# Moving three quarters of the first tile's expert queries in between its first slots

## The chip, the cores and the metric

The kernel runs on one core of a Trainium2 chip. The metric is the device time of one execution in microseconds (us). TensorE multiplies matrices into PSUM, VectorE and ScalarE do the elementwise work, GpSimd issues the gathers, SyncE issues the other loads and stores; the traces call them PE, DVE, ACT, POOL and SP. All their DMAs run on the core's 16 DMA engines.

## The reference

One decoder layer is computed for 512 prompt tokens with 16 learned meta tokens ahead of them, and for 64 sample tokens. Each token goes through a combined projection, differential attention and a gated delta rule, an output projection, and then a product-key expert mixer, whose core is:

```python
def block(xb):
    q = (xb @ wq).reshape(-1, HP, 2, DPK // 2)
    s = jnp.einsum('thcd,hcnd->thcn', q, keys).astype(jnp.float32)
    s1, i1 = lax.top_k(s[:, :, 0], PEER_TOPK)
    s2, i2 = lax.top_k(s[:, :, 1], PEER_TOPK)
    cand = (s1[..., :, None] + s2[..., None, :]).reshape(-1, HP, PEER_TOPK * PEER_TOPK)
    sc, ci = lax.top_k(cand, PEER_TOPK)
    e = jnp.take_along_axis(i1, ci // PEER_TOPK, axis=-1) * NK + jnp.take_along_axis(i2, ci % PEER_TOPK, axis=-1)
    gate = jax.nn.softmax(sc, axis=-1)
    h = jnp.einsum('td,thkd->thk', xb, u[e]).astype(jnp.float32)
    w = (gate * jax.nn.gelu(h, approximate=False)).astype(xb.dtype)
    return jnp.einsum('thk,thkd->td', w, v[e])
```

There are 8 heads (HP) with 16 experts each (PEER_TOPK), so each token reads 128 of 16384 experts. An expert has a row u and a row v of 1024 float32 numbers, which lie side by side in one table.

## The kernel before

The tokens are four prompt tiles of 128 (t = 0 to 3) and a last tile of 64 sample tokens, whose experts are split over two halves of the partitions. The part ahead of the slots projects all tiles, does the sample attention, the delta rule of the last tile and of prompt tile 0, the attention of prompt tile 0 and its output projection. Then comes one long loop over 576 slots: slot m takes expert number n of each token of tile t. For each slot

- POOL gathers 128 rows of 8 KB (1 MB) into one of 8 buffers (`uv`, RING = 8), at line 977; it needs the expert numbers `eidx` of the slot's head, and that slot m - 8 has been used (`s_vd` of PE, or `s_va` where DVE added it);
- DVE multiplies the u half with the normed tokens and sums (line 1797), ACT makes gelu and weight (lines 1356 and 1360) and, for a slot that PE adds, a diagonal matrix (line 1367, one of 4 buffers);
- PE adds the v half with two matrix products of 512 columns into PSUM (line 2228), banks 0 and 1, over all slots of the tile. For some slots (`added_here`, line 647) DVE adds the v half to `hres` instead (line 1770), with no diagonal and no work for PE.

The rest of a layer (the next tile's delta rule, attention, output projection, queries and choice of experts) stands between these slots. Every engine has its own program, in which the order is written out by due times: each piece of work is a stream that yields its due time in slots, and ahead of slot m an engine first runs all steps that are due: PE up to m + 1.3 (SUM), ACT up to m + 0.4 (WEIGH), DVE up to m, POOL up to m - 8 + 1.5. An engine waits only where its program waits for a semaphore.

For the first tile the queries come in four groups g = 0 to 3, each for two heads (`queries`, line 2180): four steps of 8 products each with the weights of the group (`L2195`), then the products with the keys, the scores (`L2205`). ACT copies queries (line 1320) and scores (line 1328) (`query_copy`). Before, all are due ahead of slot 0 (`route_at(0, ...)` is -54 + 1.05 k). The weights of groups 2 and 3 are loaded by SP into the places of the first two (`route_loads`, parts 4 and 5, line 786), when the scores of groups 0 and 1 are done (`s_s2p`). The expert numbers are chosen by DVE (`choose`): for the first tile head 0 alone, head 1 alone, and then the pairs 2-3, 4-5 and 6-7. Head h has slots 16 h to 16 h + 15. Before, these pairs are due from slot 1.5, 15.5 and 29.5 on, and each takes about 14 slots. The delta rule of tile 1 (`gdn(2)`, 36 steps and its output) is due from slot 11.5 on at 0.85 slots a step, and uses the PSUM banks 4 to 7 that the queries use too; the attention of tile 1 is due from slot 50 on and waits for the output of that delta rule.

## Time and profile before

| | us |
|---|---|
| median of 3 runs | 2042.04 (2041.55 to 2044.48) |
| the profiled execution: its own time | 2041.71 |
| the profiled execution: span of the trace | 2039.9 |

| engine | busy us, share of the span |
|---|---|
| PE | 1684.6 (83%) |
| DVE | 1350.9 (66%) |
| ACT | 795.9 (39%) |
| POOL | 770.7 (38%) |

The loads of the DMA engines and the time at which each engine reaches a slot are read from the rows further down. The first gather is issued at 485.6 us of the span, the slots then run to the end. 1.8 us lie around the span.

### The profile page before, as it was taken

To read this page: it belongs to the slowest core of one execution; us is meant where nothing else is said; L and a number is where in the kernel's file an instruction comes from. 1 tells how busy PE (TensorE), PEld (TensorE's weight loads), DVE (VectorE), ACT (ScalarE), POOL (GpSimd) and SP (SyncE) were. 2 spreads that over 40 slices of the span, in tenths; PEclk is the share of its full clock that TensorE was granted. 3 is DMA by queue.
4 is the path that set the end of the run, shared out by engine and by line. 5 is a ranking of instruction groups with operands and counts; after the bars stand their busy time and mean duration, and the time that the engine had idled before them with its cause. 6 is when DMAs were issued, how large, how long until landed. Compare 5 with 4: busy or idle time off the path is not lost.

```text
span 2039.9 us, 20195 instructions
## 1 busy us (share of the span) xinstructions
PE 1684.6 (83%) x6163; PEld 849.3 (42%) x6163; DVE 1350.9 (66%) x3035; ACT 795.9 (39%) x2359; POOL 770.7 (38%) x670
## 2 busy tenths in 40 slices
PE   7898899988998878889787888977897657866877
PEld 2334364547453344445334444533463223532211
DVE  1344514345898666887766788775698977679544
ACT  1334312222546433563543346362344433333432
POOL 2211100111444433435454353633444555554442
PEclk9998899999999988999999899998999788987999
DMA  9999623138999999999999999999999999999997
GB/s 345 369 370 369 215 79 114 47 119 330 395 423 413 428 427 428 426 420 410 427 415 429 426 426 403 420 425 394 425 427 427 427 427 427 427 427 427 427 428 314
DMA packets 137301, 759.68 MB, mean 372 GB/s; under 512 B 15295, under 2 KB 24399, under 8 KB 60760
## 3 DMA queue, kind: packets, MB, share of 16 engines
q0 software_dynamic: 88448, 622.22, 73.5%
q1 hardware_dynamic: 44112, 124.93, 16.4%
q10 hardware_dynamic: 4632, 11.23, 1.4%
q8 instruction: 49, 0.80, 0.1%
q14 instruction: 60, 0.49, 0.1%
HBM read 742.35 MB, written 16.26 MB: 372 GB/s over the span
## 4 chain that ended last, share of the span: by engine, by line
PE 34%; DMA 34%; DVE 17%; ACT 7%; issue 5%; POOL 3%; SPq 0%; ACTq 0%; DVEq 0%; POOLq 0%
DMA sb_uv<-in_peer_uv,sb_eidx 29%; PE bank L2228 14%; DVE sb_uv L1797 7%; PE bank L1818 7%; PE bank L2195 3%; DVE sb_hres L1770 2%; POOL sb_uv L977 2%; DMA sb_hres<-pre_conv 2%; ACT sb_diag L1367 1%; PE bank L2137 1%; DMA sb_w<-in_w_sections 1%; DMA sb_zone<-in_w_route 1%; PE bank L1932 1%; ACT sb_ew L1360 1%; PE bank L1944 1%
## 5 line engine op out<-in xcount | busy, mean ns | idle before, releaser
L2228 PE MATMUL bank<-sb_uv,sb_diag 128*128 128x512 f32 (+1 forms) x1812 | 926.3, 647 | 274.8 <-ACT sb_diag L1367 265.0
L977 POOL DMA_INDIRECT sb_uv<-in_peer_uv,sb_eidx x576 | 689.3, 1197 | 845.7 <-PE bank L2228 647.7
L1797 DVE CUSTOM_DVE_ANT_0 sb_uv<-sb_uv,sb_xn 128x1024 f32<-128x1024 f32 x576 | 699.6, 1220 | 295.5 <-DMA sb_uv<-in_peer_uv,sb_eidx 292.9
L2228 PEld LDWEIGHTS bank<-sb_uv,sb_diag 128*128 128x128 f32 (+1 forms) x1812 | 325.5, 195 | 756.2 <-ACT sb_diag L1367 441.8
L1356 ACT ACTIVATE sb_gel<-sb_h 128x1 f32<-128x1 f32 x576 | 116.2, 202 | 769.4 <-DVE sb_h L1797 767.0
L1818 PE MATMUL bank<-sb_w,sb_xnT 128*128 128x512 f32 (+1 forms) x560 | 267.3, 619 | 16.8 <-DVE sb_xnT L1385 8.3
L1367 ACT ACTIVATE sb_diag<-sb_stay,sb_ew 128x128 f32<-128x128 f32 (+1 forms) x453 | 178.4, 394 | 45.3 <-PE bank L2228 3.4
L1360 ACT ACTIVATE sb_ew<-sb_gel,sb_gate 128x1 f32<-128x1 f32 x576 | 169.7, 295 | 20.1 <-ACT sb_gel L1356 0.4
L1770 DVE SCALAR_TENSOR_TENSOR sb_hres<-sb_uv,sb_ew,sb_hres 128x1024 f32<-128x1024 f32 x123 | 157.5, 1281 | 4.1 <-ACT sb_ew L1360 4.1
L1818 PEld LDWEIGHTS bank<-sb_w,sb_xnT 128*128 128x128 f32 (+1 forms) x560 | 98.3, 187 | 139.7 <-issue 118.3
L2195 PEld LDWEIGHTS bank<-sb_rT,sb_zone 128*128 128x128 f32 x1024 | 124.1, 195 | 20.9 <-issue 20.1
L2195 PE MATMUL bank<-sb_rT,sb_zone 128*128 128x128 f32 x1024 | 125.6, 279 | 2.5 <-issue 1.8
L901 POOL TENSOR_TENSOR sb_rstd<-sb_ms,sb_minus_half 128x8 f32<-128x8 f32 (+1 forms) x10 | 16.4, 1642 | 113.2 <-DVE sb_ms L1472 113.2
L1797 DVE DVE_READ_ACCUMULATOR2_ANT sb_h<- 128x1 f32 x576 | 46.9, 81 | 0.0
L1356 ACT ACT_TABLE_LOAD x33 | 42.3, 1283 | 0.6
L1444 DVE TENSOR_TENSOR sb_xin<-sb_xin,sb_taps 128x2048 f32<-128x2048 f32 (+1 forms) x8 | 18.3, 2288 | 33.9 <-DMA sb_xin<-pre_conv 33.9
L1701 DVE FIND_INDEX8 sb_tix<-sb_top,sb_score 128x8 uint32<-128x128 f32 x144 | 38.4, 283 | 0.0
L1444 DVE TENSOR_TENSOR sb_hres<-sb_hres,sb_taps 128x2048 f32<-128x2048 f32 (+1 forms) x7 | 16.0, 2292 | 30.2 <-DMA sb_hres<-pre_conv 30.2
L1697 DVE MAX8 sb_top<-sb_score 128x8 f32<-128x128 f32 x144 | 31.4, 278 | 7.0 <-ACT sb_score L1328 6.9
L2137 PE MATMUL bank<-sb_mix_kept,sb_rT 128*128 128x512 f32 x64 | 31.3, 626 | 4.4 <-ACT sb_rT L1283 3.6
L1536 DVE TENSOR_TENSOR sb_X<-sb_X,bank 128x256 f32<-128x256 f32 (+1 forms) x36 | 14.7, 407 | 30.4 <-PE bank L1944 28.8
L2195 PEld LDWEIGHTS bank<-sb_rT,sb_held 128*128 128x128 f32 x256 | 31.9, 197 | 6.8 <-issue 6.8
(352 smaller groups left out, 1610.9 us busy)
## 6 DMA issues: line engine op xcount, KB each, us to landing
sb_zone<-in_w_route SPq DMA_DIRECT2D x14, 2304.0 KB, 12.2
sb_w<-in_w_sections SPq DMA_DIRECT2D x40, 512.0 KB, 8.9
sb_uv<-in_peer_uv,sb_eidx POOLq DMA_INDIRECT x576, 14.0
sb_sS<-in_cache_kT SPq DMA_DIRECT2D x32, 256.0 KB, 8.4
sb_zone<-in_cache_kT SPq DMA_DIRECT2D x32, 256.0 KB, 7.3
sb_held<-in_cache_v SPq DMA_DIRECT2D x32, 256.0 KB, 9.2
sb_zone<-in_cache_v SPq DMA_DIRECT2D x32, 256.0 KB, 9.5
sb_hres<-pre_conv POOLq DMA_DIRECT2D x6, 1024.0 KB, 8.9
```

Source lines behind the costliest of these rows:

```text
L977: nc.gpsimd.indirect_dma_start(uv[:, m % RING, :], None, i["peer_uv"], bass.IndirectOffsetOnAxis(ap=eidx[:, t % 2, n:n + 1], axis=0)).then ...
L1356: nc.scalar.activation(G["gel"][:, at], G["h"][:, at], ACT.Gelu).then_inc(s_dg, 1)
L1360: nc.scalar.activation(G["ew"][:, at], G["gel"][:, at], ACT.Copy, scale=gate[:, t % 2, n:n + 1]).then_inc(s_dg, 1)
L1367: nc.scalar.activation(G["diag"][:, d % DIAGS, 0:cols], eye, ACT.Copy, scale=G["ew"][:, at]).then_inc(s_dg, 1)
L1444: count.done(nc.vector.tensor_tensor(x, x, cw[0:rows], ALU.mult), s_conv)
L1701: n_used = count.inc(nc.vector.max_index(tix[:, q, k:k + 8], top[:, q, k:k + 8], sets[q]), s_cut if k and q == quads[-1] else s_tk)
L1770: nc.vector.scalar_tensor_tensor(hres[:, t % 2, :], uv[:, m % RING, D:2 * D], G["ew"][:, m % 8:m % 8 + 1], hres[:, t % 2, :], ALU.mult, AL ...
L1797: nc.vector.tensor_tensor_reduce(out=uv[:, m % RING, 0:D], in0=uv[:, m % RING, 0:D], in1=xn2[:, t % 2, :], scale=1.0, scalar=0.0, op0=ALU. ...
L1818: ins = nc.tensor.matmul(bank[b][0:rows, :], lhsT=xT(t)[:, kk, :], rhs=F["w"][:, piece % PIECES, kk % 2, :], start=kk == 0, stop=kk == KC - 1)
L2137: ins = nc.tensor.matmul(bank[6 + half][:, :], lhsT=R["rT"][:, k, :], rhs=mixer_row(n, half, k), start=k == 0, stop=k == KC - 1)
L2195: ins = nc.tensor.matmul(bank[6 + j % 2][:, 128 * s:128 * s + 128], lhsT=weights_part(n, g + 2)[:, k, 128 * s:128 * s + 128], rhs=R["rT"][ ...
L2228: ins = nc.tensor.matmul(bank[half][0:rows, :], lhsT=G["diag"][:, d % DIAGS, 0:rows], rhs=uv[:, m % RING, D + 512 * half:D + 512 * half + ...
```

## The change

Groups 1 to 3 of the first tile's queries get due times between slots 0.6 and 13.2 (`query_at`) in place of -31 to -4.7, on PE and on ACT. DVE adds the first three slots of tile 0 to `hres`, so that PE's sum for this tile starts at slot 3. As one added slot now follows another, the second waits for the first. The choices of the pairs 2-3, 4-5 and 6-7 are due 3.7 slots later (5.2, 19.2, 33.2), and the delta rule of tile 1 is due 3.5 slots later (15). What is computed is the same.

```diff
@@ -210,7 +210,7 @@
 def gdn_at(u, k):
-    return SLOTS * (u - 2) + 11.5 + 0.85 * k
+    return SLOTS * (u - 2) + (15 if u == 2 else 11.5) + 0.85 * k
@@ -242,10 +242,18 @@
+def query_at(n, g, k):
+    if n == 0 and g:
+        return (0.6, 5.0, 9.4)[g - 1] + 0.42 * (k - 14)
+    return route_at(n, k + 8 * g)
+
 def choose_at(n, heads, k):
     if n == 0 and len(heads) == 1:
         return -30 + 15 * heads[0] + k
-    return SLOTS * (n - 1) + (101 if n < PT else 108) + (14 if n == 0 or n == PT else 11.5) * (heads[0] // 2) + (14.5 if n == 0 else 0) + k
+    if n == 0:
+        return 5.2 + 14 * (heads[0] // 2 - 1) + k
+    return SLOTS * (n - 1) + (101 if n < PT else 108) + (14 if n == PT else 11.5) * (heads[0] // 2) + k
@@ -646,6 +654,8 @@
         def added_here(m):
             t, n = ALL[m]
+            if t == 0 and n < 3:
+                return True
             return t < PT and n % 5 in (1, 4) and (t + 1 == PT or 33 <= n < 50 or 62 <= n < 105)
@@ -1312,13 +1322,13 @@
                 def query_copy(n, g):
-                    yield route_at(n, 21 + 8 * j)
+                    yield query_at(n, j, 21)
...
-                    yield route_at(n, 23 + 8 * j)
+                    yield query_at(n, j, 23)
@@ -1767,6 +1777,8 @@
                     dve.wait_ge(s_dg, weight_steps(m) + 2)
+                    if m and added_here(m - 1):
+                        dve.wait_ge(s_va, added_before(m))
@@ -2182,7 +2194,7 @@
                     for s in range(4):
-                        yield route_at(n, 14 + 8 * j + 2 * s)
+                        yield query_at(n, j, 14 + 2 * s)
@@ -2195,7 +2207,7 @@
-                    yield route_at(n, 22 + 8 * j)
+                    yield query_at(n, j, 22)
@@ -2226,7 +2238,7 @@
-                                               start=n == 0, stop=n == slots(t) - 1)
+                                               start=not n or not t and n == 3, stop=n == slots(t) - 1)
```

## Rows read from the trace of the kernel before

**Rows 1.** The page, its 40 slices of 51 us: DMA busy tenths and rate.
```profile
DMA  9999623138999999999999999999999999999997
GB/s 345 369 370 369 215 79 114 47 119 330 395 423 413 428 427 428 426 420 410 427 415 429 426 426 403 420 425 394 425 427 427 427 427 427 427 427 427 427 428 314
```

**Rows 2.** Stretches of 20 us: length, busy time of PE, PEld, DVE, ACT, POOL, clock, DMA.
```profile
500.00:520.00 20.00, 16.11 (x66) 9.61 (x65) 15.75 (x61) 9.19 (x28) 4.79 (x5) 0.91 0.87 353
...
540.00:560.00 20.00, 17.18 (x61) 8.80 (x60) 19.71 (x69) 9.36 (x27) 7.61 (x7) 1.00 1.01 426
...
600.00:620.00 20.00, 16.82 (x72) 8.51 (x72) 19.63 (x47) 8.94 (x22) 8.38 (x7) 1.00 0.98 388
```

**Rows 3.** Stretches of 2 us around the first gathers, same columns.
```profile
484.00:486.00 2.00, 2.00 (x20) 2.00 (x19) 1.21 (x7) 0.79 (x2) 0.39 (x1) 1.00 0.44 92
486.00:488.00 2.00, 2.00 (x20) 2.00 (x19) 1.93 (x13) 0.00 (x0) 1.65 (x2) 1.00 0.78 276
...
510.00:512.00 2.00, 2.00 (x4) 0.89 (x3) 1.85 (x11) 1.60 (x7) 0.00 (x0) 0.50 0.82 348
512.00:514.00 2.00, 2.00 (x6) 0.82 (x5) 1.33 (x5) 0.79 (x3) 0.99 (x1) 1.00 0.09 37
514.00:516.00 2.00, 2.00 (x6) 0.89 (x5) 1.94 (x8) 0.93 (x4) 1.38 (x1) 1.00 0.80 193
```

**Rows 4.** Timeline of POOL: the gathers of slots 0, 7, 8 and 46.
```profile
485.61 1.09 POOL L977 DMA_INDIRECT sb_uv<-in_peer_uv,sb_eidx  x1 [18.33 <-DVE sb_eidx L1754]
...
494.48 0.94 POOL L977 DMA_INDIRECT sb_uv<-in_peer_uv,sb_eidx  x1 [0.30 <-issue]
512.66 0.99 POOL L977 DMA_INDIRECT sb_uv<-in_peer_uv,sb_eidx  x1 [17.23 <-PE bank L2228]
...
609.25 1.85 POOL L977 DMA_INDIRECT sb_uv<-in_peer_uv,sb_eidx  x1 [4.54 <-PE bank L2228]
```

**Rows 5.** Timeline of PE: queries 1 and 3, scores, slots 0-10, transposes, slots 17-18.
```profile
475.46 7.31 PE L2195 MATMUL bank<-sb_rT,sb_zone 128*128 128x128 f32 x64
...
494.80 9.04 PE L2195 MATMUL bank<-sb_rT,sb_zone 128*128 128x128 f32 x64 [0.65 <-DMA sb_zone<-in_w_route]
504.53 1.16 PE L2205 MATMUL bank<-sb_zone,sb_q2T 128*128 128x128 f32 x8 [0.69 <-ACT sb_q2T L1320]
508.89 20.66 PE L2228 MATMUL bank<-sb_uv,sb_diag 128*128 128x512 f32 x44 [3.21 <-ACT sb_gel L1356]
...
532.89 0.60 PE L1901 MATMUL bank<-sb_stay,sb_held 128*128 128x128 f32 x4
...
551.74 3.60 PE L2228 MATMUL bank<-sb_uv,sb_diag 128*128 128x512 f32 x8
```

**Rows 6.** The chain of work that ended last: load of group 3's weights, from its issue.
```profile
484.64 10.12 DMA sb_zone<-in_w_route
```

**Rows 7.** Timeline of ACT: the last queries and scores copied, then slot 0's gelu.
```profile
503.88 0.60 ACT L1320 ACTIVATE sb_q2T<-bank 128x512 f32<-128x512 f32 x1 [8.90 <-PE bank L2195]
505.72 0.69 ACT L1328 ACTIVATE sb_score<-bank,sb_rstd 128x512 f32<-128x512 f32 x1 [1.25 <-PE bank L2205]
506.43 1.28 ACT L1356 ACT_TABLE_LOAD   x1
```

**Rows 8.** Timeline of DVE: reads of slots 0, 1, 8, 22 and 38, and one added slot.
```profile
496.10 1.23 DVE L1797 CUSTOM_DVE_ANT_0 sb_uv<-sb_uv,sb_xn 128x1024 f32<-128x1024 f32 x1 [0.51 <-DMA sb_uv<-in_peer_uv,sb_eidx]
...
499.45 1.23 DVE L1797 CUSTOM_DVE_ANT_0 sb_uv<-sb_uv,sb_xn 128x1024 f32<-128x1024 f32 x1 [2.12 <-DMA sb_uv<-in_peer_uv,sb_eidx]
...
518.50 1.23 DVE L1797 CUSTOM_DVE_ANT_0 sb_uv<-sb_uv,sb_xn 128x1024 f32<-128x1024 f32 x1 [2.25 <-DMA sb_uv<-in_peer_uv,sb_eidx]
...
559.97 1.20 DVE L1797 CUSTOM_DVE_ANT_0 sb_uv<-sb_uv,sb_xn 128x1024 f32<-128x1024 f32 x1
...
594.97 1.28 DVE L1770 SCALAR_TENSOR_TENSOR sb_hres<-sb_uv,sb_ew,sb_hres 128x1024 f32<-128x1024 f32 x1
...
602.69 1.21 DVE L1797 CUSTOM_DVE_ANT_0 sb_uv<-sb_uv,sb_xn 128x1024 f32<-128x1024 f32 x1
```

## The prediction, made before the changed kernel ran

> **What bounds the kernel now.** I read the page's slices first: from the 11th slice on the DMA engines are nine tenths busy or more, at 395 to 433 GB/s with 427 as the level they hold [rows 1]. So from about 500 us to the end the kernel is a stream of gathers, 1 MB each, one per 1049 KB / 427 GB/s = 2.46 us. An edit can only move the end by changing when this stream starts, what else it carries, and where it has holes. The chain of waits names DMA, PE and DVE in turn, because the ring of 8 buffers ties them; I use it for single links only.
>
> Then I looked for the holes near the change. At its start: group 0's choice releases gather 0 at 485.61, gathers 1 to 7 follow by 494.48, and gather 8 is issued only at 512.66, after POOL waited 17.23 us for PE [rows 4]. In the stretches of 2 us the rate falls to 348, 37 and 193 GB/s from 510 to 516 [rows 3]: (79 + 390 + 234) x 2 / 427 = **3.3 us** of hole. Its cause is read on PE and ACT. Group 3's queries wait for their weights, which take 10.12 us from issue [rows 6], run from 494.80 for 9.04 us, and the scores follow at 504.53 [rows 5]; ACT stands in its own program until the scores are copied at 505.72, loads gelu's table (1.28 us) and only then weighs slot 0 [rows 7], which DVE had read at 496.10 [rows 8]. PE starts slot 0 at 508.89 [rows 5]. The next hole is in 600 to 620, 388 GB/s, (427 - 388) x 20 / 427 = **1.8 us** [rows 2]; there DVE is busy 19.63 of 20 us and gather 46 waits 4.54 us for PE, which follows DVE [rows 4, 8]. DVE is as full in 540 to 560 (19.71) [rows 2].
>
> **The change part by part.** *Ahead of the slots.* The chain to gather 0 (group 0, its scores, head 0's choice) is untouched: 485.61 stays. Nothing paces PE in slots 0 to 2, since DVE adds them and PE's loop waits for nothing there; so group 1's queries still start right behind group 0's scores at 475.46 and take 7.31 us, as now [rows 5]. Group 1's scores stand on PE ahead of slot 3 (3.96 is under 4.3) and wait for ACT's copy of the queries, which stands ahead of slot 4 there (3.54 is over 3.4). PE then idles from about 482.8 to 505.
>
> *The load of group 3's weights* (2304 KB, 5.5 us at 427 GB/s) waits for group 1's scores. SP has no other due load behind it in this stretch. Now it is issued at 484.64 [rows 6] and moves (92 x 2 + 276 x 2) GB/s us = 0.74 MB in 484 to 488 [rows 3], before gathers can use the engines: gather 8, issued into an idle DMA at 512.66, brings traffic back at about 515.1 and is read at 518.50 [rows 3, 4, 8], so issue to traffic is 2.4 us and gather 0's traffic starts at 488.0. Later, these bytes compete with gathers: **+1.7 us**.
>
> *The first slots.* Without that load in front, gather 0 lands 518.50 - 512.66 = 5.8 us after issue, at 491.5 instead of 496, but DVE is choosing head 1 until 495.6 and takes it at once (it waited 0.51 us for it before [rows 8]). Slots 0 and 1 are read by 498, ACT loads the table and has slot 0's weight near 498.8 (1.28 + 0.5 us behind the read), DVE adds slot 0 in 1.28 us [rows 8], and gather 8 is issued near **500** instead of 512.66, gathers 9 and 10 near 502.5 and 505. The three additions cost DVE 3.8 us, hidden in its waits for DMA (2.12 and 2.25 us before slots 1 and 8 alone [rows 8]). Traffic of gathers 0 to 7 lasts until about 507.7, so the hole is filled: **-3.3 us**. Slot 3's weight is made near 504.5; then ACT copies group 1's queries (0.60), PE makes the scores, ACT copies them (0.69) and PE adds slot 3. PE comes from 22 us of idleness, and after 3.21 us of it at 508.89 it ran at half clock to 512 [rows 3, 5]; I take 1 us more for the scores and 1 us for slot 3, which ends near 509.6.
>
> *PE between slots 4 and 15.* This is the disputed term. From 509.6 PE has 8 query steps of 7.31 / 4 = 1.83 us, two scores of 1.16 and slots at 3.60 / 2, less their overlap, 1.75 us [rows 5]. A slot with one step is 3.6 us against 2.46 of the gathers, so the lead of the ring is eaten: slot 7 ends at 523.9, slot 8 with scores 526.9, slot 9 with two steps 532.3, slot 12 542.4, slot 14 547.7 and slot 15 551.3 (the last two with the delta rule's first steps; one group of four transposes is 0.60 [rows 5], four such at most 2.4). Without a hole slot m lands at 488.0 + 5.5 + 2.46 (m + 1) + 2.3 (from end of traffic, 511.7, to slot 7's read, 514.0), and for no hole gather m + 8 has to be out 4.7 us before slot m + 7 lands. Slot 12 frees gather 20 at 542.7, wanted at 540.3: 2.4 us late; slot 15 frees gather 23 at 551.6, wanted at 547.7: 3.9. The bounds are 0 (ring and three additions cover it all) and 5. I take the part between these two: **+3.0 us**.
>
> *The delta rule and the choices 3.5 slots later.* DVE's work per slot beside the reads is (19.71 - 7 x 1.2) / 7 = 1.6 us in 540 to 560, when it reads slots 15 to 21 (22 is read at 559.97) [rows 2, 8]; 3.6 slots later means some 5.8 us more left for slots 22 to 50. Against that slot 22, which DVE read at 559.97, now lands near 556.5 and is read then, 3.5 us earlier. DVE is thus 2 us later by slot 50, but at the point that matters, slot 38 now (read 602.69, gather 46 out at 609.25 [rows 4, 8]) and slot 42 afterwards, it has 4 gathers' time (9.8 us) for 8 us of its own. The second hole closes or returns: between -1.8 and +2. I take **-1.8 us**, as slot 42 comes 2 us inside its bound. The attention of tile 1 stays at slot 50, 0.3 slots behind the delta rule's output; PE waits for that output, and slot 50's product queues behind it, but slot 49 is one that DVE adds, so this costs nothing unless DVE is late.
>
> Sum: +1.7 - 3.3 + 3.0 - 1.8 = -0.4, or **-0.5 us** with 0.1 for DVE's earlier slot 0. Against the profiled execution, 2041.71, that is 2041.2; the median is 0.33 above it, so 2041.5. About 0.2% (4.1 us) is what a measurement of this kernel can tell from no change, and the forecast is far inside it.
>
> **A rule beside the rows.** The load of group 3's weights will share the engines with gathers 7 to 11. The row has 10.12 us for 2304 KB while gathers ran [rows 6], twice the 5.5 us that the bytes need alone. The Trainium skill (DMA: Bandwidth & Descriptors, Queues, rings and completion order) says that a DMA engine alternates between queues packet by packet. By that rule the load takes about half of the traffic and lands near 518, ahead of its use at slot 9; if queues were served one after the other instead, gathers 8 and 9 would land 5.5 us later, with the same sum, as DVE waits there anyway.
>
> **The rivals.** *A, both holes go and PE keeps up.* For it: a ring of 8 buffers with three slots freed early; against it: 3.6 us a slot on PE. It gives -3.3 - 1.8, with the start's +1.7 or nothing: 2036.6 to 2038.9. Chance 0.24.
> *B, PE becomes the bound (slower).* Place: slots 4 to 15 on PE. Each us by which slot 15 ends after 551.3 is a us more. From 555 on (0.3 us more in each of the steps, scores and slots there) the kernel is over 0.2% slower; twice that gives +7. Nothing in the rows shows such waits, but ACT must stand for PE's step twice there. 2044 to 2049, chance 0.16.
> *C, the second hole returns*, wider, as the choices, the additions from slot 33 and the attention meet: -0.4 + 1.8 + 2 = 2045. Chance 0.10.
> *D, PE stays at the lower clock in slots 3 to 13.* In 500 to 520, with 3.2 us of idleness, the mean clock was 0.91 [rows 2]. If PE ran its 34 us there at half, it would cost 34 us less what the ring hides, some 25: 2066. PE has no pause there by the count above, which speaks against it. The Trainium skill (TensorE: Matmul & The Clock Gate, What's actually happening) says that the low clock is the default and activity lifts it, so that the long idleness ahead speaks against this change; rows show the price of one such start only. Chance 0.02.
> *E, the edit doesn't do what it says:* gather 8 waits as before, because the scores of group 1 come late and ACT stands for them; +1.7 alone, 2043.7. Chance 0.03.
>
> **How the numbers follow.** Forecast 0.45, A 0.24, B 0.16, C 0.10, D 0.02, E 0.03. Faster by over 0.2% (below 2038.0) needs most of A: 0.17. Slower by over 0.2% (above 2046.1) is most of B's upper part, some of C, and D: 0.12. The same: 0.71. The range leaves out 2 in 10 at most: 2037.3 to 2045.8.
>
> **What would show it.** Right: gather 8 near 500, no stretch below 400 GB/s in 506 to 520, the load of group 3's weights issued near 507.5, PE idle from 483 to 505, PE full from 507 to 545 with DVE waiting for DMA, some 3 us of missing traffic between 530 and 556, and 600 to 640 near 427 GB/s. Wrong: a rate of 427 right through 530 to 556 (A), more than 5 us missing there (B), a hole above 2 us in 610 to 660 (C), or a clock below 0.9 in 520 to 545 (D).

## The result, and the profile after

The change is slower: 2048.29 us against 2043.1 us (medians of 10 runs each; 2045.12 to 2052.22 against 2036.28 to 2046.22), a ratio of 1.0027 with the 95% interval 1.0014 to 1.0039. The forecast was 2041.5 and its range ended at 2045.8. The profiled execution took 2048.91 us, span 2047.1, both 7.2 us more than before; the medians differ by 5.2. The code has moved down by 10 to 12 lines in this part: slot products are at L2240, query steps at L2207, scores at L2217, DVE's reads at L1809, its additions at L1782, gathers at L987.

The slices of the page, to be laid beside [rows 1]:

```profile
DMA  9999623137999999999999999999999999999997
GB/s 345 370 381 354 217 73 113 47 142 313 408 404 373 426 428 428 426 426 413 427 414 427 427 426 403 419 425 380 428 426 422 419 427 426 427 428 426 428 426 325
```

The 11th to 13th slices, from 512 to 665 us, read 408, 404, 373 where before they read 395, 423, 413: the loss is in the 12th and 13th, between the reads of slots 22 and 64. The stretches there, with the columns of [rows 2, 3] (length; busy time of PE, PEld, DVE, ACT, POOL; clock; DMA share; GB/s). First two more of the kernel before:

```profile
480.00:500.00 20.00, 17.43 (x137) 16.86 (x137) 13.70 (x64) 3.87 (x8) 7.68 (x8) 0.91 0.86 349
...
620.00:640.00 20.00, 15.22 (x34) 6.17 (x35) 17.31 (x29) 10.53 (x36) 10.47 (x9) 0.83 1.01 422
```

and those of the change:

```profile
480.00:500.00 20.00, 1.73 (x16) 1.54 (x14) 17.15 (x65) 4.46 (x11) 9.34 (x9) 0.59 0.76 300
...
484.00:486.00 2.00, 0.00 (x0) 0.00 (x0) 1.85 (x13) 0.01 (x1) 1.12 (x2) 0.50 0.00 0
486.00:488.00 2.00, 0.00 (x0) 0.00 (x0) 1.90 (x12) 0.00 (x0) 1.70 (x2) 0.50 0.80 213
500.00:520.00 20.00, 17.64 (x89) 12.72 (x90) 12.98 (x38) 5.44 (x17) 6.87 (x6) 0.81 1.01 428
...
540.00:560.00 20.00, 17.47 (x71) 9.93 (x70) 15.01 (x33) 15.82 (x39) 7.74 (x7) 1.00 0.99 383
560.00:580.00 20.00, 19.80 (x82) 11.53 (x81) 19.90 (x75) 8.42 (x29) 11.01 (x8) 1.00 0.98 385
...
600.00:620.00 20.00, 15.40 (x68) 8.57 (x67) 19.79 (x61) 7.20 (x22) 7.91 (x8) 0.92 1.00 398
620.00:640.00 20.00, 17.15 (x56) 7.68 (x56) 15.69 (x33) 8.82 (x29) 8.21 (x7) 0.91 0.86 311
640.00:660.00 20.00, 16.77 (x58) 8.64 (x59) 17.04 (x37) 14.25 (x38) 9.64 (x8) 0.91 1.01 415
```

Counted as the prediction counts, as us of traffic missing against 427 GB/s, every term can be read. The first hole is gone: 428 GB/s in 500 to 520 where [rows 2] had 353, -3.5 us. The load that no longer runs ahead of the gathers is +2.3 us in 480 to 500. In 520 to 600 the change misses 4.1 us, (44 + 42) x 20 / 427 = 4.0 of them in two stretches, and the kernel before 0.5: +3.7 (78 x 20 / 427). And in 600 to 660 the hole is 7.4 us (116 x 20 / 427 = 5.4 of it in 620 to 640) where it was 2.2: +5.2. The sum is 2.3 - 3.5 + 3.7 + 5.2 = 7.7 us. The span grew by 7.2, but that is made up otherwise: gather 0 went out 1.0 us sooner in this profile, slot 100 is read 6.5 us later behind it, and the rest of the loop, where the code is the same, took 1.8 us more. With the 20 us stretches counted from gather 0's issue in each profile, the four terms are +2.0, -3.7, +4.5 and +4.6, together 7.4 us, which is what slot 64 is late behind gather 0.

The gathers of slots 0, 7, 8, 11, 46 and 50 on POOL answer to [rows 4], slots 11 and 50 being new ones:

```profile
484.57 1.09 POOL L987 DMA_INDIRECT sb_uv<-in_peer_uv,sb_eidx  x1 [18.33 <-DVE sb_eidx L1764]
...
493.43 0.93 POOL L987 DMA_INDIRECT sb_uv<-in_peer_uv,sb_eidx  x1 [0.30 <-issue]
497.60 1.68 POOL L987 DMA_INDIRECT sb_uv<-in_peer_uv,sb_eidx  x1 [3.24 <-DVE sb_hres L1782]
...
508.07 0.95 POOL L987 DMA_INDIRECT sb_uv<-in_peer_uv,sb_eidx  x1 [4.11 <-PE bank L2240]
...
610.55 1.18 POOL L987 DMA_INDIRECT sb_uv<-in_peer_uv,sb_eidx  x1 [2.56 <-PE bank L2240]
...
624.63 0.94 POOL L987 DMA_INDIRECT sb_uv<-in_peer_uv,sb_eidx  x1 [5.44 <-PE bank L2240]
```

Gather 8 goes out 13.0 us behind gather 0 and no longer 27.1 us. PE's timeline, for [rows 5]: group 1's queries, its scores behind the idle time, slot 3, the pattern of step and slot, the last scores, and slot 15's product:

```profile
474.42 7.31 PE L2207 MATMUL bank<-sb_rT,sb_zone 128*128 128x128 f32 x64
502.36 2.08 PE L2217 MATMUL bank<-sb_zone,sb_q2T 128*128 128x128 f32 x8 [20.62 <-ACT sb_q2T L1330]
504.23 3.57 PE L2240 MATMUL bank<-sb_uv,sb_diag 128*128 128x512 f32 x4
507.63 1.95 PE L2207 MATMUL bank<-sb_rT,sb_zone 128*128 128x128 f32 x16
509.42 1.88 PE L2240 MATMUL bank<-sb_uv,sb_diag 128*128 128x512 f32 x4
...
536.55 1.05 PE L2217 MATMUL bank<-sb_zone,sb_q2T 128*128 128x128 f32 x8
...
546.37 1.88 PE L2240 MATMUL bank<-sb_uv,sb_diag 128*128 128x512 f32 x4
```

From 502.36 to 548.25 PE has no pause. A slot with a step takes 511.14 - 507.63 = 3.5 us, the next step starting at 511.14. So PE is through slot 15 at 548.25, 3 us sooner than the prediction had it. What is later than forecast is DVE. Its timeline, for [rows 8]: the read of slot 8, the first steps of the delta rule and of the choice, the reads of slots 16 and 22, and the two longest waits near the second hole:

```profile
516.46 1.23 DVE L1809 CUSTOM_DVE_ANT_0 sb_uv<-sb_uv,sb_xn 128x1024 f32<-128x1024 f32 x1 [4.95 <-DMA sb_uv<-in_peer_uv,sb_eidx]
...
537.72 0.69 DVE L1513 TENSOR_TENSOR sb_kb<-sb_held,sb_beta_all 128x512 f32<-128x512 f32 x1 [3.86 <-PE bank L2217]
...
543.55 0.69 DVE L1755 TENSOR_TENSOR sb_oh<-sb_seats,sb_spread 128x1024 uint16<-128x1024 uint16 x1 [2.79 <-ACT sb_spread L1346]
544.16 1.22 DVE L1809 CUSTOM_DVE_ANT_0 sb_uv<-sb_uv,sb_xn 128x1024 f32<-128x1024 f32 x1
...
563.03 1.22 DVE L1809 CUSTOM_DVE_ANT_0 sb_uv<-sb_uv,sb_xn 128x1024 f32<-128x1024 f32 x1
...
625.49 0.69 DVE L1558 TENSOR_TENSOR sb_dl<-sb_U,bank 64x512 f32<-64x512 f32 x1 [2.23 <-PE bank L2005]
...
639.53 0.69 DVE L1583 TENSOR_TENSOR sb_hres<-bank,sb_ors 128x512 f32<-128x512 f32 x1 [1.91 <-POOL sb_ors L917]
```

The row at 537.72 is the one to stop at. It is the first step of tile 1's delta rule, and it stands 3.86 us for the *scores* of tile 0, which it doesn't read. Its program waits there because the delta rule uses places that the queries use too; I call this a reuse wait. The code of before has that wait too, in front of this step (and ACT has one in front of its own first steps):

```python
if u >= 2:
    dve.wait_ge(s_s2p, 4 * t)
```

For u = 2 it asks for all four score products of the first tile. Before, these were done at 504.53 [rows 5], ahead of slot 0, and the wait cost nothing. Now the last of them stands on PE ahead of slot 12, at 536.55, and DVE is there at 533.9. The second long wait, at 543.55, comes from the same late PE by another way. DVE needs `spread` from ACT, and ACT has to copy PE's last queries and scores first. ACT's timeline:

```profile
520.13 0.60 ACT L1330 ACTIVATE sb_q2T<-bank 128x512 f32<-128x512 f32 x1 [8.61 <-PE bank L2207]
...
535.04 0.60 ACT L1330 ACTIVATE sb_q2T<-bank 128x512 f32<-128x512 f32 x1 [8.49 <-PE bank L2207]
...
537.65 0.69 ACT L1338 ACTIVATE sb_score<-bank,sb_rstd 128x512 f32<-128x512 f32 x1 [1.10 <-PE bank L2217]
...
540.12 1.28 ACT L1169 ACTIVATE sb_kd<-sb_held,sb_eG 128x128 f32<-128x128 f32 x4
541.31 1.26 ACT L1171 ACTIVATE sb_kbg<-sb_held,sb_bG 128x128 f32<-128x128 f32 x4
542.48 1.04 ACT L1346 ACTIVATE sb_spread<-sb_cabf 128x1024 uint16<-128x1024 f32 x1
```

ACT had stood 8.5 us for PE's queries and 1.1 for the scores; behind their copy it had two weights, kd and kbg to do ahead of the `spread` that DVE wanted. ACT's own reuse wait stands behind the scores' copy and cost it nothing.

### The profile page after: what moved, and what is told of

It reads as the page before. It is cut to its first block, busy times and chain, and to the rows that moved or that the text cites. A ratio compares the mean times of both kernels' runs of the same rounds, so it can differ in the third digit from the quotient of the medians.

```text
span 2047.1 us, 20170 instructions
## 1 busy us (share of the span) xinstructions
PE 1687.8 (82%) x6151; PEld 848.8 (41%) x6151; DVE 1353.2 (66%) x3038; ACT 793.9 (39%) x2356; POOL 782.8 (38%) x670
## 4 chain that ended last, share of the span: by engine, by line
PE 33%; DMA 30%; DVE 19%; ACT 7%; issue 5%; POOL 3%; ACTq 0%; DVEq 0%; POOLq 0%
DMA sb_uv<-in_peer_uv,sb_eidx 27%; PE bank L2240 14%; DVE sb_uv L1809 8%; PE bank L1830 6%; PE bank L2207 3%; DMA sb_hres<-pre_conv 2%; POOL sb_uv L987 2%; DVE sb_hres L1782 2%; PE bank L2149 1%; ACT sb_diag L1377 1%; DMA sb_xin<-pre_conv 1%; ACT sb_ew L1370 1%; DVE sb_tix L1711 1%; DVE sb_top L1707 1%; ACT L1366 1%
## 5 line engine op out<-in xcount | busy, mean ns | idle before, releaser
L2240 PE MATMUL bank<-sb_uv,sb_diag 128*128 128x512 f32 (+1 forms) x1800 | 931.6, 652 | 261.6 <-ACT sb_diag L1377 254.6
L987 POOL DMA_INDIRECT sb_uv<-in_peer_uv,sb_eidx x576 | 702.1, 1219 | 840.6 <-PE bank L2240 636.1
L1809 DVE CUSTOM_DVE_ANT_0 sb_uv<-sb_uv,sb_xn 128x1024 f32<-128x1024 f32 x576 | 699.8, 1221 | 290.9 <-DMA sb_uv<-in_peer_uv,sb_eidx 288.2
L2240 PEld LDWEIGHTS bank<-sb_uv,sb_diag 128*128 128x128 f32 (+1 forms) x1800 | 324.0, 196 | 741.1 <-ACT sb_diag L1377 436.6
L1782 DVE SCALAR_TENSOR_TENSOR sb_hres<-sb_uv,sb_ew,sb_hres 128x1024 f32<-128x1024 f32 x126 | 161.2, 1280 | 5.2 <-ACT sb_ew L1370 4.9
L2207 PEld LDWEIGHTS bank<-sb_rT,sb_zone 128*128 128x128 f32 x1024 | 124.6, 195 | 24.8 <-issue 24.8
L2207 PE MATMUL bank<-sb_rT,sb_zone 128*128 128x128 f32 x1024 | 125.5, 277 | 1.8 <-issue 1.8
L1809 DVE DVE_READ_ACCUMULATOR2_ANT sb_h<- 128x1 f32 x576 | 47.0, 82 | 0.0
L2217 PE MATMUL bank<-sb_zone,sb_q2T 128*128 128x128 f32 x128 | 18.1, 287 | 22.0 <-ACT sb_q2T L1330 22.0
L2207 PEld LDWEIGHTS bank<-sb_rT,sb_held 128*128 128x128 f32 x256 | 32.1, 198 | 6.8 <-issue 6.8
```

The lines of the kernel that those rows point to most:

```text
L987: nc.gpsimd.indirect_dma_start(uv[:, m % RING, :], None, i["peer_uv"], bass.IndirectOffsetOnAxis(ap=eidx[:, t % 2, n:n + 1], axis=0)).then ...
L1782: nc.vector.scalar_tensor_tensor(hres[:, t % 2, :], uv[:, m % RING, D:2 * D], G["ew"][:, m % 8:m % 8 + 1], hres[:, t % 2, :], ALU.mult, AL ...
L1809: nc.vector.tensor_tensor_reduce(out=uv[:, m % RING, 0:D], in0=uv[:, m % RING, 0:D], in1=xn2[:, t % 2, :], scale=1.0, scalar=0.0, op0=ALU. ...
L2207: ins = nc.tensor.matmul(bank[6 + j % 2][:, 128 * s:128 * s + 128], lhsT=weights_part(n, g + 2)[:, k, 128 * s:128 * s + 128], rhs=R["rT"][ ...
L2240: ins = nc.tensor.matmul(bank[half][0:rows, :], lhsT=G["diag"][:, d % DIAGS, 0:rows], rhs=uv[:, m % RING, D + 512 * half:D + 512 * half + ...
```

## The experiments

Sixteen kernels were run, four at a time on one chip beside the kernel before. The medians of before in these four groups were 2042.23, 2042.2, 2042.24 and 2041.95. Single executions of one kernel scatter by several us. The time from gather 0's issue to DVE's read of a slot seems to scatter much less: slots 22 to 64 take 109.3 to 109.7 us in all of before, added_only, group3_only, group3_added and groups23, and 112.8 in both the change and light_queries. With one profile for each kernel, the scatter of one slot's time itself isn't known. The table has it for slots 16, 22 and 64 from each kernel's one profile, then the ratio that slot 64 alone would give, 1 + (its time - 183.8) / 2042, and the measured ratio with its 95% interval.

| kernel | slot 16 | slot 22 | slot 64 | by slot 64 | measured ratio |
|---|---|---|---|---|---|
| before | 59.5 | 74.4 | 183.8 | 1 | 1 |
| the change | 59.6 | 78.5 | 191.2 | 1.0036 | 1.0027 (1.0014 to 1.0039) |
| late_dve | 53.3 | 72.2 | 184.6 | 1.0004 | 1.0004 (0.9988 to 1.002) |
| light_queries | 52.8 | 71.7 | 184.4 | 1.0003 | 0.9996 (0.9981 to 1.001) |
| gdn_13_5 | 63.4 | 80.1 | 190.7 | 1.0034 | 1.0028 (1.0012 to 1.0045) |
| gdn_14_5 | 59.7 | 78.8 | 190.1 | 1.0031 | 1.0023 (1.001 to 1.0036) |
| gdn_15_5 | 57.2 | 78.4 | 195.4 | 1.0057 | 1.0053 (1.0034 to 1.0072) |
| no_added | 63.5 | 82.3 | 193.8 | 1.0049 | 1.0044 (1.0026 to 1.0061) |
| added_only | 63.2 | 78.0 | 187.3 | 1.0017 | 1.0002 (0.9989 to 1.0014) |
| groups23 | 62.8 | 77.6 | 187.3 | 1.0017 | 1.0014 (0.9998 to 1.0029) |
| group3_only | 56.2 | 71.1 | 180.5 | 0.9984 | 0.9986 (0.9971 to 1.0001) |
| group3_added | 56.3 | 71.1 | 180.7 | 0.9985 | 0.9987 (0.9974 to 0.9999) |
| group3_gdn | 51.0 | 72.7 | 183.1 | 0.9997 | 1.0005 (0.999 to 1.0021) |
| group3_choices | 55.5 | 71.2 | 180.8 | 0.9985 | 0.9982 (0.9966 to 0.9997) |
| group3_both | 56.9 | 72.6 | 181.6 | 0.9989 | 0.9991 (0.9975 to 1.0006) |
| tight | 54.1 | 74.7 | 189.2 | 1.0026 | 1.0028 (1.0013 to 1.0042) |
| tight_13_5 | 59.2 | 75.9 | 186.6 | 1.0014 | 1.0012 (0.9994 to 1.003) |
| late_scores | 60.6 | 79.5 | 191.4 | 1.0037 | 1.0047 (1.0031 to 1.0062) |

The two last columns agree within the intervals for all but added_only. So the loss or gain of these kernels is complete by slot 64 as far as can be told, and differences of its times are used as an account below. This takes for granted that the parts add up, which added_only, further down, speaks against.

### Is it the later work or the queries?

**late_dve**: the kernel before with the later delta rule and choices alone.

```diff
-    return SLOTS * (u - 2) + 11.5 + 0.85 * k
+    return SLOTS * (u - 2) + (15 if u == 2 else 11.5) + 0.85 * k
...
-    return SLOTS * (n - 1) + (101 if n < PT else 108) + (14 if n == 0 or n == PT else 11.5) * (heads[0] // 2) + (14.5 if n == 0 else 0) + k
+    return SLOTS * (n - 1) + (101 if n < PT else 108) + (14 if n == 0 or n == PT else 11.5) * (heads[0] // 2) + (18.2 if n == 0 else 0) + k
```

> The kernel before with only two due times changed: the delta rule of tile 1 from 11.5 to 15, the choices of the three pairs 3.7 slots later. Queries and additions stand as before. Theory LATE (the later work on DVE meets the additions from slot 33 on and makes the hole of 5.4 us in 620 to 640): 3 to 6 us slower than before, traffic missing in 600 to 660 worth 5 us or more. Theory STEP (with 15 in place of 11.5, PE's step 32 of the delta rule, due 42.2, falls ahead of PE's slot 41, while the step of DVE that it waits for, due 41.35, stands ahead of DVE's slot 42): the same, as the due times are the same. Theory PE (the queries between slots 4 and 15 hold the ring, and all that follows is late by it): within 1.5 us of before, 2 us missing in 600 to 660.

**light_queries**: the change with one of eight products in each query step of groups 2 and 3. It leaves out seven eighths of these products, so heads 4 to 7 of the first tile get other experts.

```diff
-                        for k in range(KC):
+                        parts = range(1 if n == 0 and g >= 2 else KC)
+                        for k in parts:
```

> The changed kernel, in which the queries of groups 2 and 3 of the first tile use only the first of their 8 products (part of the computation left out; the experts chosen for heads 4 to 7 of the first tile are others). It takes 12.8 us of PE's work out of slots 4 to 12. PE: the 4.1 us missing in 540 to 580 are gone and the kernel is 4 to 6 us faster than the change, about as fast as before or faster by 1. STEP and LATE: the holes in 540 to 580 go, but as DVE is the bound from slot 15 on, the hole in 620 to 640 takes part of it, and the kernel is under 3 us faster than the change.

**gdn_14_5** and **gdn_15_5**: the change with the delta rule half a slot sooner, or half a slot later (15.5 in the same place).

```diff
-    return SLOTS * (u - 2) + (15 if u == 2 else 11.5) + 0.85 * k
+    return SLOTS * (u - 2) + (14.5 if u == 2 else 11.5) + 0.85 * k
```

> The changed kernel with the delta rule of tile 1 due from 14.5 instead of 15, exactly 3 slots after the old 11.5, so that each step falls against the slots as before. STEP: the hole in 620 to 640 shrinks from 5.4 to under 2.5 us and the kernel is 3 to 4 us faster than the change, 1 to 2 us slower than before. LATE: half a slot earlier is worth under 1 us. PE: no difference from the change, 5 us slower than before.

> The changed kernel with the delta rule of tile 1 due from 15.5, exactly 4 slots after the old 11.5: later than the change, but with the steps against the slots as before. STEP: the hole in 620 to 640 shrinks to under 3 us, 2 to 4 us faster than the change. LATE: 1 us slower than the change, a wider hole. PE: no difference from the change.

late_dve is as fast as the kernel before (2043.16 us), light_queries too (2042.8). So LATE alone falls, and the change's loss needs PE's query work. The two half slots speak against STEP: 15.5 costs 6 us more than 15 (2054.25 us), 14.5 gives back 1.6 (2046.65). But no theory expected these 6 us: PE had no difference, LATE had 1 us. They stay unexplained; the trace has them in 600 to 660, where 11.5 us of traffic are missing in place of 7.4. The later work isn't free, though: from slot 22 to slot 64 the kernel before takes 109.4 us, late_dve 112.4, light_queries and the change 112.8. late_dve gains 2.2 us ahead of slot 22, where DVE has less to do, and pays 3.0 behind it. In light_queries the two waits are gone; its DVE timeline, same steps as above:

```profile
533.49 0.68 DVE L1513 TENSOR_TENSOR sb_kb<-sb_held,sb_beta_all 128x512 f32<-128x512 f32 x1
...
536.95 0.69 DVE L1755 TENSOR_TENSOR sb_oh<-sb_seats,sb_spread 128x1024 uint16<-128x1024 uint16 x1 [0.42 <-ACT sb_spread L1346]
537.56 1.22 DVE L1809 CUSTOM_DVE_ANT_0 sb_uv<-sb_uv,sb_xn 128x1024 f32<-128x1024 f32 x1
```

3.86 + 2.79 - 0.42 = 6.2 us, and slot 16 is read at 52.8 in place of 59.6, 6.8 us sooner.

### What the early refill, the additions and the number of moved groups are worth

**group3_only** moves group 3 alone; choices, delta rule and the product of slots 0 to 2 stay as before. **group3_added** has the change's three additions besides.

```diff
+def query_at(n, g, k):
+    if n == 0 and g == 3:
+        return 0.6 + 0.42 * (k - 14)
+    return route_at(n, k + 8 * g)
```

> As group3_added without the three additions of DVE: PE adds slots 0 to 2. Tells what the additions give. Theory REFILL: gather 8 then waits until PE has added slot 0, which its own group 3 steps stand behind only from slot 0.6 on, so that it goes out nearly as early; slots 0 to 2 cost PE 1.8 us each at its higher clock and DVE is rid of 3 x 1.28 us. Slot 22 near 72 to 74, slot 64 near 181 to 184, ratio 0.9985 to 1.0. Rival COVERED: ratio 1.000, slot 64 near 184.

> The kernel before with only group 3's queries moved between the slots (due 0.6 + 0.42 (k - 14), at slots 0.6 to 4.4) and slots 0 to 2 added by DVE; groups 1 and 2, the choices and the delta rule stay as before. Theory REFILL: gather 8 goes out some 10 us earlier than in the kernel before, as there is a slot weighed ahead of group 3's scores, PE has 7.3 + 1.2 us more between slots 0 and 5 and not 25 us between slots 0 and 14, and nothing behind is late. DVE reads slot 22 near 72 us behind gather 0's issue (74.4 before, 71.7 in light_queries) and slot 64 near 181 (183.8). Time 2 to 3 us under the kernel before: ratio 0.9985 to 0.999. Rival COVERED: the hole at 510 to 516 us is worth nothing, as DVE is the bound from slot 12 on in both; slot 64 near 184, ratio 1.000.

**no_added**: the change without the additions. **added_only**: the kernel before with them.

```diff
-            if t == 0 and n < 3:
-                return True
```

> The change without its three additions: the queries of groups 1 to 3 between the slots, choices and delta rule late, PE adds slots 0 to 2. Theory PE (what PE does between slots 0 and 14 is what sets DVE's later slots): 3 slots of 1.75 us come back to PE, 5.2 us, part of which falls in its idle time before slot 3; slot 22 is read 1 to 5 us later than in the change (78.5 there), and the time is 1 to 5 us above it: ratio 1.003 to 1.0055 of the kernel before. Rival LATE (only the later choices and delta rule cost): as the change or, as DVE is rid of 3.8 us, up to 4 us under it, ratio 1.001 to 1.0027.

> The kernel before with DVE adding slots 0 to 2, and nothing else. In it ACT still stands in its program until the last scores are copied, and only then weighs slot 0, so gather 8 can go out only some 2 to 3 us earlier than the 27.05 us behind gather 0 that the kernel before has (PE's slow first slot left out). Theory: within 1 us of the kernel before, ratio 0.9995 to 1.0005, slot 64 near 183. Rival (the additions alone fill the hole at 510 to 516): 3 us less, ratio 0.9985. Second rival (three additions cost DVE 3.8 us where it is the bound): slot 64 near 187, ratio 1.0015.

**groups23**: group3_only with group 2 between the slots as well.

```diff
-    if n == 0 and g == 3:
-        return 0.6 + 0.42 * (k - 14)
+    if n == 0 and g > 1:
+        return (0.6, 5.0)[g - 2] + 0.42 * (k - 14)
```

> group3_only with groups 2 and 3 between the slots (due 0.6 and 5.0), group 1 ahead of them, choices and delta rule as before, no additions by DVE. Twice the moved PE work of group3_only (16.9 us in place of 8.5), two thirds of the change's, and nothing late behind it. Theory LOAD (what PE does beyond its slots there eats the ring's lead, whatever else is late): slots 1 to 9 cost PE 3.6 us each, DVE reads slot 22 at 73 to 76 us behind gather 0's issue (71.1 in group3_only, 78.5 in the change, 82.3 in no_added), slot 64 at 183 to 186; time 0 to +2 us to the kernel before, ratio 1.000 to 1.001. Rival LATE (it is the late choices and delta rule that cost, through slots 22 to 64): as group3_only, slot 22 near 71, ratio 0.9986.

REFILL stands, by slot 64 more than by the times, whose intervals end at 1.0001 and 0.9999. With 8.5 us of PE work moved and nothing late, slot 64 comes 3.3 us sooner, what the prediction gave for the first hole, and the times are 2039.43 and 2038.5 us. COVERED, which had slot 64 near 184, falls. The additions give nothing there (180.7 against 180.5). In the change they do: no_added is 3.3 us slower (2051.56), slot 64 is 2.6 us later. added_only loses 3.5 us at slot 64, by its second rival (three additions on a DVE that is the bound), but its time, 2043.43, shows only 1.2 of them; that stays unresolved. groups23 came out above the expectation at slot 22 (77.6, 73 to 76 expected) and at slot 64 (187.3, 183 to 186 expected), and within it by the time (+1.6 us): the second group turns -3.3 into +3.5 us at slot 64, though the choices and the delta rule stood where they did before. Its DVE timeline shows how, for its delta rule is due at 11.5 and its last scores run on PE at 522.14:

```profile
523.31 0.69 DVE L1511 TENSOR_TENSOR sb_kb<-sb_held,sb_beta_all 128x512 f32<-128x512 f32 x1 [3.44 <-PE bank L2215]
...
533.44 0.69 DVE L1517 COPY sb_kqT<-bank 128x512 f32<-128x512 f32 x1 [3.13 <-PE bank L1911]
```

The first is the wait for the scores again. The second is for transposes that PE makes for the delta rule. no_added has the first wait too, and longer (PE has three slots more ahead of the scores):

```profile
541.60 0.69 DVE L1511 TENSOR_TENSOR sb_kb<-sb_held,sb_beta_all 128x512 f32<-128x512 f32 x1 [7.28 <-PE bank L2215]
```

### Which of the late things costs

**group3_gdn** and **group3_choices**: group3_only with the delta rule at 15, or with the choices 3.7 slots later. **gdn_13_5**: the change with 13.5 in place of 15. The delta rule's line is that of late_dve; the choices':

```diff
-        return 1.5 + 14 * (heads[0] // 2 - 1) + k
+        return 5.2 + 14 * (heads[0] // 2 - 1) + k
```

> group3_only with the delta rule of tile 1 due at 15 in place of 11.5, choices as before. With group3_choices it tells which of the two late things costs between slots 22 and 64, where the change needs 112.7 us, the kernel before 109.4 and group3_only 109.4. Theory: the delta rule, as the attention of tile 1 stands at slot 50 and waits for its output: slot 22 near 71, slots 22 to 64 take 112 us, ratio 1.000. Rival: the choices: then as group3_only, 109.4 and ratio 0.9986.

> group3_only with the choices of the pairs 3.7 slots later, the delta rule as before at 11.5. Theory (the delta rule is what costs): slot 22 at 68 to 71, since DVE has less to do ahead of it, slots 22 to 64 in 109.4 to 111 us, ratio 0.998 to 0.999. Rival (the choices cost, as the pair 6-7 then ends close to the attention of tile 1 and the additions from slot 33 on): 112 us, ratio 1.000.

> The change with its delta rule due at 13.5 in place of 15. In gdn_15_5 slots 22 to 64 took 117.0 us, in the change 112.7, in gdn_14_5 111.3. Theory (each half slot later costs behind slot 22, while slot 22 itself is set by PE): slot 22 at 78.5 to 80, as the first steps of the delta rule now meet the last queries on PE, slots 22 to 64 in 109.5 to 111, time 0 to 2 us under gdn_14_5, ratio 1.0013 to 1.0025. Rival (the delta rule's steps on PE among the queries cost as much as they give back): slot 22 at 81 or later, ratio 1.003.

It is the delta rule: 2042.63 against 2039.43 us, slot 64 2.6 us later. The later choices cost nothing (2038.39, slot 64 at 180.8); this is the lowest median of all, by 0.1 us. The new hole of group3_gdn stands in one stretch, where group3_only misses only 0.6 us; windows of group3_only (the line of 500 to 520 is used further down) and, in the next fence, of group3_gdn:

```profile
500.00:520.00 20.00, 19.84 (x87) 11.80 (x87) 16.93 (x62) 8.25 (x26) 8.90 (x8) 1.00 1.01 427
...
580.00:600.00 20.00, 17.30 (x71) 9.74 (x70) 19.93 (x72) 8.66 (x29) 8.79 (x8) 1.00 1.01 414
```

```profile
580.00:600.00 20.00, 17.49 (x79) 11.18 (x78) 19.65 (x63) 7.82 (x25) 9.92 (x9) 0.91 0.94 343
```

(414 - 343) x 20 / 427 = 3.3 us, with DVE full in both. The next stretches partly make up for each other (382 and 423 GB/s in group3_only, 424 and 395 in group3_gdn), and over 560 to 660 the difference is 3.0 us. Why the later delta rule makes this hole wasn't tested. gdn_13_5 fits neither side well: slots 22 to 64 take 110.6 us as expected, but slot 14 is read at 54.9 in place of 47.0, and the time, 2048.77, is that of the change. The earlier the delta rule, the sooner DVE comes to a wait whose end PE sets:

```profile
534.32 0.69 DVE L1513 TENSOR_TENSOR sb_kb<-sb_held,sb_beta_all 128x512 f32<-128x512 f32 x1 [6.33 <-PE bank L2217]
```

### The wait for the scores

**tight** packs the queries closer, so that the last scores stand ahead of slot 9; **tight_13_5** has the delta rule at 13.5 too; **late_scores** moves group 3 a slot back.

```diff
-        return (0.6, 5.0, 9.4)[g - 1] + 0.42 * (k - 14)
+        return (0.6, 3.9, 7.2)[g - 1] + 0.36 * (k - 14)
```

```diff
-        return (0.6, 5.0, 9.4)[g - 1] + 0.42 * (k - 14)
+        return (0.6, 5.0, 10.4)[g - 1] + 0.42 * (k - 14)
```

> The change with its queries packed closer: groups due at 0.6, 3.9 and 7.2 with 0.36 slots a step, so that group 3's scores stand on PE ahead of slot 9 and no longer ahead of slot 12. The work, the choices and the delta rule (15) stay. Theory GATE (the first step of tile 1's delta rule on DVE, and ACT's step with it, wait for the last of the first tile's scores, 4 t, which the code has always asked for; PE now comes to them after DVE has reached slot 15): the scores come 3 slots of PE earlier, 3 x 1.75 = 5.2 us, at about 531.3 in the times of the change's trace, before DVE stands for them at 533.9. The waits of 3.86 and 2.79 us go, slot 16 is read 53.3 to 55 us behind gather 0's issue (59.6 in the change), slot 22 at 72 to 74 (78.5), slot 64 at 185 to 187 (191.2), ratio 1.000 to 1.001. Rival RING (PE's slots come late and with them the gathers, so that DVE waits for DMA or for PE's load as such): PE's work between slots 3 and 15 is the same 36 us, slots 4 to 8 come later still; slot 16 at 59 to 61, slot 22 at 78 or later, ratio 1.0025 to 1.0035.

> As tight, with the delta rule due at 13.5 in place of 15. Theory GATE: DVE comes to slot 13.5 some 4 us sooner than to slot 15 and stands about 1 to 2 us for the scores, but the delta rule's steps come 1.5 slots earlier, so that slots 22 to 64 take 110 to 111 us; slot 64 at 183.5 to 186, time within 1 us of the kernel before, ratio 0.9995 to 1.0005. Rival RING: as gdn_13_5, slot 22 at 80 and ratio 1.0028.

> The change with group 3's queries a slot later (10.4 in place of 9.4), so that its scores stand ahead of slot 13 in place of 12. Theory GATE: DVE's wait for them grows by the one slot of PE that now stands ahead of them, 1.75 us, to about 5.6 us; slot 16 at 61 to 62, slot 22 at 80 to 81, slot 64 at 192 to 194, ratio 1.0033 to 1.0045. Rival RING: PE's work is the same and slots 9 to 12 come a step earlier: as the change or under it, ratio 1.002 to 1.0027.

In tight the scores are on PE at 530.42, and DVE waits neither for them nor (0.54) much for ACT. PE's timeline, the last scores:

```profile
530.42 1.16 PE L2217 MATMUL bank<-sb_zone,sb_q2T 128*128 128x128 f32 x8 [0.69 <-ACT sb_q2T L1330]
531.42 8.75 PE L2240 MATMUL bank<-sb_uv,sb_diag 128*128 128x512 f32 x20
```

and DVE's:

```profile
539.35 0.69 DVE L1755 TENSOR_TENSOR sb_oh<-sb_seats,sb_spread 128x1024 uint16<-128x1024 uint16 x1 [0.54 <-ACT sb_spread L1346]
...
545.02 0.69 DVE L1519 COPY sb_kqT<-bank 128x512 f32<-128x512 f32 x1 [3.23 <-PE bank L1913]
```

Slot 16 is read at 54.1, as GATE said, and not at RING's 59 to 61. But the next step of the delta rule, which copies transposes that PE makes, stands 3.23 us for them: PE had five slots of backlog first (8.75 us, x20), then other transposes and a sixth slot. So 3.8 of the 5.5 us are left at slot 22 and 2.0 at slot 64. In the measured time nothing is left: 2047.72 us, ratio 1.0028 as in the change, which is in RING's range. GATE is right on the wait and wrong on its worth: it is the first of several links by which DVE's delta rule hangs on a PE that is behind. The traffic of tight says the same. In 520 to 600 it misses 0.5 us and no longer 4.1, with the same work on PE (whose slot 12 is over some 2 us sooner there, an estimate from the x20 row), but behind it, in 600 to 660, 6.7 us are missing:

```profile
600.00:620.00 20.00, 16.04 (x62) 8.61 (x63) 19.80 (x59) 7.51 (x22) 6.40 (x6) 0.87 1.01 407
620.00:640.00 20.00, 15.63 (x59) 7.14 (x57) 15.61 (x32) 8.26 (x28) 9.19 (x8) 0.96 0.83 306
```

late_scores goes the other way as GATE said, by a little less (5.6 us of wait were expected, slot 64 at 192 to 194): the wait grows to 5.30 us,

```profile
539.63 0.69 DVE L1513 TENSOR_TENSOR sb_kb<-sb_held,sb_beta_all 128x512 f32<-128x512 f32 x1 [5.30 <-PE bank L2217]
```

slots 16 and 22 come 1.0 us later and the ratio is 1.0047 (slot 64 moved by 0.2 only). With the delta rule at 13.5 the closer packing is worth more: gdn_13_5 to tight_13_5 is 4.1 us at slot 64 and 2048.77 to 2044.1 us. The expectation had it within 1 us of the kernel before; the median is 2.2 us above, with an interval that includes 1, and slot 64 comes 2.8 us later. No run took the reuse wait itself out; these runs only move the work that ends it.

**group3_both**, the additions and the later choices together, was a test of the gain:

> The kernel before with group 3 alone between the slots (due 0.6), DVE's additions of slots 0 to 2 and the choices of the pairs 3.7 slots later, the delta rule as before at 11.5: group3_choices with the additions. Group3_choices had slot 64 at 180.8 and ratio 0.9982; group3_added beside group3_only showed the additions to be worth nothing there. Expected: slot 64 at 180 to 181.5, ratio 0.998 to 0.999, that is 2 to 4 us under the kernel before. Rival (the measured gain of the group3 kernels is scatter): ratio 1.000.

2040.33 us, ratio 0.9991, slot 64 at 181.6: at the edge of what was expected, and the rival (scatter) isn't ruled out by this run. All four kernels that move group 3 alone and leave the delta rule lie below 1, at 0.9982 to 0.9991; two of the intervals include 1. The gain is some 2 to 4 us, at the edge of what can be told.

## Why the prediction was wrong

**The start** was right: gather 0 within 1.0 us of where it was, group 1's queries at once behind the scores (474.42, 7.31 us), PE idle 20.6 us, gather 8 13.0 us behind gather 0 (14.4 forecast), group 3's weights issued at 504.46 (507.5 forecast).

**The first hole, -3.3 us**, was right. The traffic shows -3.5 (428 GB/s in 506 to 520), and group3_only has 3.3 us at slot 64.

**The load, +1.7 us**: 2.3 by the same count, 2.0 counted from gather 0.

**The load of group 3's weights among the gathers** took 12.0 us from issue to landing, by the DMA issues of the change:

```profile
sb_zone<-in_w_route SPq DMA_DIRECT2D x1, 2304.0 KB, 12.0
```

Its bytes need 5.5 us alone. Issued at 504.5 it landed at 516.5, ahead of its use, and was 46% of the 5.1 MB that moved in these 12.0 us (429 GB/s). The Trainium skill (DMA: Bandwidth & Descriptors, Queues, rings and completion order) says that a DMA engine takes the queues that have work in turn, packet by packet; the share of about half agrees with it, though the trace doesn't show the single turns.

**PE between slots 4 and 15, +3.0 us.** PE's own times were right and a little too long: 3.5 us a slot with a step, slot 15 done at 548.3 against 551.3. The traffic that it was to cost is 3.7 us in 520 to 600. So the number came out, but not by the mechanism: in 530 to 556, where 3 us were forecast, (427 - 401) x 26 / 427 = 1.6 us are missing, and tight, with as much work on PE, misses 0.5 us in 520 to 600. What was wrong is that the price was looked for in the gathers alone. DVE's program also waits for PE, by the delta rule's first steps, and that path isn't buffered by eight slots. Rival B (2044 to 2049 us, chance 0.16) has the measured time in its range and names the right engine, but not what to look for: it asked for slot 15 to end after 551.3 and for more than 5 us missing in 530 to 556.

**The delta rule and the choices later, -1.8 us: this is the step that failed**, and its sentence on slot 22 most of all. It had slot 22 read near 556.5, 70.9 us behind gather 0, because it lands by then. It was read at 78.5. light_queries and group3_only, at 71.7 and 71.1, show that the figure holds where PE has less to do. The step took DVE to be led by DMA up to slot 22, and put the waits of DVE's own program for PE at nothing. But DVE stands 6.65 us in two such waits, at slots 15 and 16, and as it is full afterwards (19.90 of 20 us in 560 to 580) it doesn't make them up. These two aren't the whole of it: in tight they are gone but for 0.54 us, the next wait grew to 3.23 us, and slot 22 is still read at 74.7. Besides, the later delta rule costs 2.6 us (group3_gdn) where -1.8 was taken; that the same DVE work then falls into a stretch that is already full would explain it, but isn't shown. The bounds of the step, -1.8 to +2, were set from DVE's count of work alone; no bound for a wait of the delta rule was made. Rival C, the second hole returning (chance 0.10), is what the traffic shows, 7.4 us of it and not 4, and its sign, more than 2 us missing in 610 to 660, came with (427 - 371) x 50 / 427 = 6.6 us. Rival D's didn't: the clock was 1.00 in 520 to 560.

In us at slot 64 the account is: group 3 between the slots -3.3; delta rule later +2.6; choices later +0.3; groups 1 and 2 as well +10.4 (no_added less these); three additions -2.6. That is +7.4. Of the +10.4 - 2.6 = 7.8, tight gives 2.0 back with the delta rule at 15, and tight_13_5 gives 4.1 back against gdn_13_5. The rest needs PE's query work too (light_queries gives 6.8 back); the waits for transposes behind PE's backlog, 3.23 us in tight, are one part of its way to DVE. How much each further link holds wasn't taken apart, nor which link of the late delta rule makes the hole at 620 to 640; the two waits of 2.23 and 1.91 us above are candidates only.

**The sign of the sum** came out wrong since one term of four moved from -1.8 to +5.2: 7.0 us, against a range of 8.5 us in all. One reading was a little off without bearing on it: from the eleventh slice to the last but one the rate is 394 to 429 GB/s, not 395 to 433.

## What to carry to other kernels

When work is moved past other work, list every wait in the code whose count it raises, not only the consumers of its data: a reuse wait that was satisfied long before can become the last one. A ring of buffers hides a late producer only from those who read through the ring; an engine that meets it by another semaphore feels it at once, and here, where that engine was full behind that point, the loss stayed. Taking one such wait away needn't help, as the next one behind it can take its place. And a hole can be filled with a third of the moved work: moving group 3 alone brought the whole gain, moving the other two groups as well only cost.

## What the runs showed of the hardware

After 20.62 us of idleness PE ran at half clock (1.2 of 2.4 GHz), as foreseen, at a little higher price: the scores took 2.08 us against 1.05 for the later ones, slot 3 took 3.57 against 1.88, 2.7 us in all where 2 were taken, and the mean clock was 0.81 in 500 to 520. In group3_only, where PE has no such pause, it was 1.00 and the stretch carries 19.84 us of PE work. The cost was hidden here, as the traffic held 428 GB/s in that stretch. The second thing is scatter: from slot 100 to the end the profiles took 1264.8 us (the kernel before) to 1271.6 us (light_queries), with the same code there, and gather 0 went out between 477.6 and 486.5 us. So a difference of 2 or 3 us between two single executions says nothing, and the early slot times, taken from gather 0, say more.
